# Two transformer-like blocks on one core: reordered weight splits, joint products, a shorter router, and the last expert pair's gates ahead of its neighbour's downs

**Profile.** The page is one execution under the profiler, slowest core; times in us unless marked ns, Lnnn a source line. Parts: engine busy times, 40 slices in busy tenths (PEclk is TensorE's granted clock), DMA queues, the critical chain, the costliest instruction groups (busy, mean ns, idle before and its releaser), DMA issues.

```text
span 1148.7 us, 17754 instructions
## 1 busy us (share of the span) xinstructions
PE 1099.5 (96%) x7038; PEld 803.4 (70%) x7038; DVE 648.0 (56%) x1342; ACT 395.6 (34%) x662; POOL 6.0 (1%) x21
## 2 busy tenths in 40 slices
PE   9899999999997999999999999999999999999994
PEld 5878778996897999999789995444444444443442
DVE  4899997726557899988898853222222222221213
ACT  5522326426454565556575321111111111111112
POOL 2000000000000000000000000000000000000000
PEclk9999999999999999999999989999999999999998
DMA  7444323544244666665453489999999999999993
GB/s 290 147 149 145 103 88 111 177 147 146 75 147 129 197 223 224 223 227 196 146 201 111 147 329 420 422 420 421 420 421 420 421 421 421 420 421 421 420 421 155
DMA packets 56550, 302.64 MB, mean 263 GB/s; under 512 B 6545, under 2 KB 7441, under 8 KB 31889
## 3 DMA queue, kind: packets, MB, share of 16 engines
q1 hardware_dynamic: 53712, 290.74, 66.2%
q10 hardware_dynamic: 2752, 10.72, 2.5%
HBM read 300.39 MB, written 1.05 MB: 262 GB/s over the span
## 4 chain that ended last, share of the span: by engine, by line
PE 77%; DMA 10%; DVE 9%; ACT 2%; issue 2%; SPq 0%; ACTq 0%; DVEq 0%
PE psum L1898 76%; DMA arena<-in_experts 5%; DMA sq<-in_experts 2%; DMA spare<-in_experts 2%; DVE arena L1076 2%; DVE arena L1079 2%; DVE w_low L1076 2%; ACT w_high L621 1%; PE psum L2575 0%; DVE x L1076 0%; DMA arena<-in_memT 0%; DVE h_low L1076 0%; DVE rt L1079 0%; DVE arena L1073 0%; ACT arena L857 0%
## 5 line engine op out<-in xcount | busy, mean ns | idle before, releaser
L1898 PE MATMUL psum<-arena 128*64 128x512 f32 (+5 forms) x1448 | 258.4, 450 | 8.8 <-DMA arena<-in_experts 2.6
L1898 PEld LDWEIGHTS psum<-arena 128*64 128x64 f32 (+2 forms) x1448 | 134.1, 161 | 133.9 <-issue 118.3
L1076 DVE TENSOR_TENSOR w_low<-ring,w_high 128x1024 fp32r<-128x1024 f32 x146 | 176.7, 1220 | 26.5 <-ACT w_high L621 26.2
L1898 PE MATMUL psum<-h_high,w_high 128*128 128x256 f32 x528 | 151.8, 288 | 8.3 <-DVE w_low L1076 4.8
L621 ACT CAST w_high<-ring 128x1024 fp32r<-128x1024 f32 x146 | 150.6, 1043 | 25.9 <-DMA ring<-in_stream 20.1
L1898 PE MATMUL psum<-h_low,w_high 128*128 128x256 f32 x528 | 149.0, 282 | 0.0
L1898 PE MATMUL psum<-h_high,w_low 128*128 128x256 f32 x528 | 148.9, 282 | 0.0
L1898 PE MATMUL psum<-y_high,w_high 128*128 128x256 f32 x480 | 137.2, 286 | 6.7 <-DVE y_low L1079 3.9
L1079 DVE SCALAR_TENSOR_TENSOR arena<-arena,psum 128x512 f32<-128x512 f32 (+1 forms) x44 | 29.1, 662 | 196.0 <-ACT arena L1026 188.9
L1898 PE MATMUL psum<-y_low,w_high 128*128 128x256 f32 x480 | 135.6, 282 | 0.0
L1898 PE MATMUL psum<-y_high,w_low 128*128 128x256 f32 x480 | 135.5, 282 | 0.0
(11 more groups left out here) (255 smaller groups left out, 1454.4 us busy)
## 6 DMA issues: line engine op xcount, KB each, us to landing
ring<-in_stream SPq DMA_DIRECT2D x180, 512.0 KB, 3.5
arena<-in_experts SPq DMA_DIRECT2D x88, 1024.0 KB, 26.3
parts<-in_experts SPq DMA_DIRECT2D x27, 1024.0 KB, 26.8
ring<-in_experts SPq DMA_DIRECT2D x27, 1024.0 KB, 26.5
spare<-in_experts SPq DMA_DIRECT2D x16, 1024.0 KB, 26.2
x<-in_experts SPq DMA_DIRECT2D x9, 1024.0 KB, 26.3
sq<-in_experts SPq DMA_DIRECT2D x8, 1024.0 KB, 26.5
h<-in_experts SPq DMA_DIRECT2D x8, 1024.0 KB, 26.4
```

The lines of the kernel that those rows point to most:

```text
L1076: return dve.tensor_tensor(o, a, b, op)
L1898: return pe.matmul(o, a, b, start=start, stop=stop, skip_group_check=True)
```

**Old kernel.**

- time, median of 3 runs (lowest to highest): 1153.62 us (1152.66 to 1155.85)
- the profiled execution: time, span: 1150.4 us, 1148.7 us
- TensorE matmul busy: 1099.5 us, 96%
- VectorE busy: 648.0 us, 56%
- ScalarE busy: 395.6 us, 34%
- DMA, mean over the span: 263 GB/s

**Task.**

```python
# first block, feed-forward layer; rms_norm divides by the root of the mean square over the 1024 channels
up = h @ w_up                                   # 1024 -> 2 * 2816
up = causal_conv3(up) + conv_b
f  = (gelu(gate) * val) @ w_down                # gate, val = the two halves of up
x  = x + rms_norm(f, gain)

# state-space branch: a linear recurrence with complex decay, per group and state
# second block, experts
hid = silu(xblk @ w_gate[e]) * (xblk @ w_up[e]) # 1024 -> 512
y  += weight * (hid @ w_down[e])                # 512 -> 1024, added back to the token's row
```

**Change tried.**

- In the opening stage the low parts of the weight units u, q, k and v are made earlier among VectorE's other work.
- In the state-space recurrence two products of 512 columns each become one of 1024, twice for each of the 16 tiles.
- Three of the norms let VectorE add the squares of the middle four tiles first, so that TensorE sums four tiles and not eight.
- In the feed-forward layer the first four units (gate and value of tiles 0 and 1) go tile row by tile row together, and the first two down units come one or two steps later (unit 0 between the gate and value units of tile 3).
- The router has 5 filler products in place of 12 and no copy of the weights and places for the first round.
- The last pair's gate and up products, with their loads, go ahead of the down products of the pair before it.

```diff
-DOWNS = {j: [j - 2] for j in range(2, FT - 2)}
+DOWNS = {j: [j - 2] for j in range(3, FT - 2)}
+BESIDE = {3: 0}
...
+GATES_AT = {p: PER_PAIR * p for p in range(PAIRS - 1)}
+GATES_AT[PAIRS - 1] = PER_PAIR * (PAIRS - 2) + 8
+DOWN_AT = {p: PER_PAIR * p + 8 for p in range(PAIRS - 2)}
+DOWN_AT.update({PAIRS - 2: LOADS - 8, PAIRS - 1: LOADS - 4})
...
             weights_low("u", 0)
             normed_split(0, h0h, h0l)
-            weights_low("u", 1)
+            weights_low("u", 2)
...
             weights_low("q", 0)
             norm_scale(1)
+            weights_low("q", 1)
...
+            weights_low("q", 2)
             link(dve.tensor_copy(powers[:, 0, 0], cos))
...
-                tt_(m1, bank, turned(j, 0), ALU.mult)
-                tt_(m2, bank, turned(j, 1), ALU.mult).then_inc(h_freed["dve"], 1)
+                tt_(mrot, both_ways(bank), turned(j), ALU.mult).then_inc(h_freed["dve"], 1)
...
+            def squares_added_between(norm):
+
+                for i in range(1, 3):
+                    dve.wait_ge(squares, 4 * (norm - 1) + i + 1)
+                    ins = tt_(sq[:, 0:2], sq[:, 0:2], sq[:, 2 * i:2 * i + 2], ALU.add)
...
-            for j in range(FT + 2):
+            first_ups = [(j, c) for j in range(2) for c in range(2)]
+            for j in range(2):
+                xb.claim(pe, ("up", j))
+            for k in range(KT):
+                if k == 6:
+                    pe.wait_ge(halved, 6)
+                    halved_sums(STAT, sq)
+                pe.wait_ge(xg_low_in, 8 + k + 1)
+                for j, c in first_ups:
+                    w_high, w_low = split_unit((("fg", "fv")[c], j))
+                    tile = slice(k * P, k * P + P)
+                    ins = mm_split(xb.bank(("up", j))[:, c * T:c * T + T], (w_high[:, tile], w_low[:, tile]),
+                                   (yh[:, k], yl[:, k]), k == 0 and c == 0, k == KT - 1)
+                    if k == KT - 1:
+                        ins.then_inc(used, 1)
...
-            for _ in range(12):
+            for _ in range(5):
                 mm(dbank[1][:, 0:P], ident[:], ones[:], True, True)
...
-            places(0)
             gather_matrix(0)
...
+                gates_and_ups(r, PAIRS - 1)
+                downs(r, PAIRS - 2)
+                hidden_turned(r, PAIRS - 1)
+                for c in range(2):
+                    pe.wait_ge(yg_low, total(r, 2 * PAIRS, 2 * PAIRS - 3 + c))
+                    scatter(c)
+                scatter_turned(r, PAIRS - 1)
+                downs(r, PAIRS - 1)
                 for c in range(2):
                     pe.wait_ge(yg_low, total(r, 2 * PAIRS, 2 * PAIRS - 1 + c))
                     scatter(c, True)
```

More of the change, by code:

```diff
@@ L54 @@
 UNITS += [("xq", i) for i in range(8)] + [("xo", i) for i in range(8)]
-DOWNS = {j: [j - 2] for j in range(2, FT - 2)}
+DOWNS = {j: [j - 2] for j in range(3, FT - 2)}
 DOWNS.update({FT - 1: [FT - 4, FT - 3], FT: [FT - 2], FT + 1: [FT - 1]})
+BESIDE = {3: 0}
 for i in range(FT + 2):
     if i < FT:
-        UNITS += [("fg", i), ("fv", i)]
+        UNITS += [("fg", i)] + [("dn", BESIDE[j]) for j in (i,) if j in BESIDE] + [("fv", i)]
     UNITS += [("dn", j) for j in DOWNS.get(i, ())]
@@ L83 @@
 LATE_RING = 6
+HIGHS = {0: (UNIT_AT["fg", 3] + 1, UNIT_AT["dn", 0] + 1), 1: (UNIT_AT["dn", 1] + 1, UNIT_AT["fg", 4] + 1)}
+LOWS = {0: (("fv", 2), ("fg", 3), ("dn", 0)), 1: (("fv", 3), ("dn", 1), ("fg", 4)), 2: (None, None, None)}
+for j in range(3, FT):
+    LOWS[j] = (("fv", j + 1) if j + 1 < FT else ("dn", FT - 3), ("dn", j - 1) if j < FT - 3 else None,
+               ("fg", j + 2) if j + 2 < FT else None)
+LOWS[FT - 2] = (("fv", FT - 1), ("dn", FT - 4), None)
+LOWS[FT - 1] = (("dn", FT - 3), ("dn", FT - 2), None)
 def high_slot(m):
@@ L676, in _ @@
             operand_high(h0h, h, KT)
+            weights_high(UNIT_AT["u", 3] + 1)
             act.wait_ge(ssm_args, 1)
@@ L1018, in gathered_lower, with gate_tanh, hidden_turned @@
                 ins.then_inc(xg_low, 1)
+            def gate_tanh(r, p):
+                act.wait_ge(expert_used, total(r, LOADS, GATES_AT[p] + KT))
+                if p or r is not None:
+                    act.wait_ge(hx_ready, total(r, PAIRS, p))
+                act.activation(gate_th, psum[4][:], ACT.Tanh, scale=0.5).then_inc(hid_th, 1)
+            def hidden_turned(r, p):
+                act.wait_ge(hT_done, total(r, PAIRS, p + 1))
+                act.copy(hT.rearrange("p f c -> p (f c)"), psum[4][:]).then_inc(hT_ready, 1)
@@ L1020, in experts_of_round, with weighed_high @@
+            def weighed_high(r, p):
+                act.wait_ge(scwT_ready, total(r, PAIRS, p + 1))
+                act.wait_ge(down_half, total(r, PAIRS, p + 1))
+                act.mul(ygh[:, 0:512], dbank[0][:], w_slot).then_inc(yg_high, 1)
+                act.wait_ge(expert_used, total(r, LOADS, DOWN_AT[p] + FE // P))
+                act.mul(ygh[:, 512:1024], dbank[1][:], w_slot).then_inc(yg_high, 1)
             def experts_of_round(r):
                 gathered_lower(r, 0)
[L1022 to L1035, removed]
@@ L1037, in _ @@
+                for p in range(PAIRS - 1):
+                    gate_tanh(r, p)
+                    gathered_lower(r, p + 1)
+                    hidden_turned(r, p)
+                    if p < PAIRS - 2:
+                        weighed_high(r, p)
+                gate_tanh(r, PAIRS - 1)
+                weighed_high(r, PAIRS - 2)
+                hidden_turned(r, PAIRS - 1)
+                weighed_high(r, PAIRS - 1)
             act.wait_ge(rounds_ready, 1)
@@ L1169, in squares_added @@
                 tt_(sq[:, 0:2], sq[:, 0:2], sq[:, 2:4], ALU.add).then_inc(halved, 1)
+            def squares_added_between(norm):
+                for i in range(1, 3):
+                    dve.wait_ge(squares, 4 * (norm - 1) + i + 1)
+                    ins = tt_(sq[:, 0:2], sq[:, 0:2], sq[:, 2 * i:2 * i + 2], ALU.add)
+                    if i == 1:
+                        link(ins)
+                ins.then_inc(halved, 1)
             def weights_low(key, i):
@@ L1243, in _ @@
                 if k == 5:
-                    weights_low("k", 3)
+                    weights_low("v", 0)
                 if k == 6:
-                    weights_low("v", 2)
+                    weights_low("v", 3)
                 tt_(a3, rot[:, 0, :, 0:w], sbb, ALU.mult)
@@ L1255, in _ @@
                     link(ts(powers[:, (k + 1) % 2, 1], ptmp[:, 2], 2.0, ALU.mult))
-                for key, i in {0: (("q", 1),), 1: (("q", 2),), 2: (("q", 3),), 3: (("k", 1),), 4: (("k", 2),),
-                               5: (("v", 1),), 6: (("v", 3),)}.get(k, ()):
+                for key, i in {0: (("q", 3),), 1: (("k", 0),), 2: (("k", 1),), 3: (("k", 2),), 4: (("k", 3),),
+                               5: (("v", 1),)}.get(k, ()):
                     weights_low(key, i)
@@ L1275, in output_matrices, with turned, both_ways @@
                         cb_[64 * g:64 * g + 64], ALU.mult, ALU.subtract).then_inc(ssm_ready, 1)
-            def turned(j, which):
-                return rot[:, which, j].unsqueeze(1).to_broadcast([P, 2, T])
+            def turned(j):
+                return rot[:, :, j].unsqueeze(2).to_broadcast([P, 2, 2, T])
+            def both_ways(v):
+                return v.unsqueeze(1).to_broadcast([P, 2, 2, T])
             def recurrence(j):
@@ L1412, in _ @@
             weights_low("out", 7)
+            squares_added_between(2)
             norm_scale(2)
@@ L1461, in _ @@
             link(dve.memset(up[:, :, :, 0:4], 0.0))
+            weights_low("fg", 1)
+            squares_added_between(4)
             weights_low("fv", 1)
@@ L1472, in scaled_up, with low_of @@
                     rb[:].unsqueeze(1).to_broadcast([P, 2, T]), ALU.mult).then_inc(x_freed["dve"], 1)
+            def low_of(unit):
+                if unit is not None:
+                    weights_low(*unit)
             squares_added(5)
@@ L1481, in _ @@
                     scaled_up(j)
[L1482 to L1485, removed]
+                low_of(LOWS[j][0])
                 dve.wait_ge(*xb.read(("up", j)))
@@ L1494, in _ @@
                 ins.then_inc(conv_g, 1)
[L1495 to L1498, removed]
+                low_of(LOWS[j][1])
                 dve.wait_ge(conv_g, j + 1)
@@ L1514, in _ @@
             weights_low("v2", 0)
[L1515 to L1520, removed]
+            squares_added_between(6)
             weights_low("v2", 1)
@@ L1833, in gathered_upper, with scatter_matrix, hidden, scatter_turned @@
                     ).then_inc(xg_high, 1)
+            def scatter_matrix(r, p):
+                if p or r is not None:
+                    dve.wait_ge(scwT_ready, total(r, PAIRS, p))
+                for e in range(2):
+                    for tt in range(TT):
+                        column = bass.ds(total(r, NE, 2 * p + e), 1)
+                        ins = ts(scw[:, tt, CAP * e:CAP * e + CAP], slots[:], rank[:, tt, column],
```

(200 more changed lines are left out.)

41 lines of the change are left out of this document (17 added, 24 removed).

**Forecast.** TensorE was taken to bound the kernel up to the experts, then their weight stream. Savings of 3.5 (feed-forward start), 2 (opening), 1.5 (tail) and 0.5 us (joint products, norms) sum to 7.5: 1153.6 to 1146 us, 1141 to 1150.5 in 8 of 10.

**Effect.** New time over old: 0.9928, so faster.

The changed kernel takes 1146.14 us, the median of 6 runs (1143.86 to 1148.06), beside 1154.38 us (1152.66 to 1157.1) for the kernel before. The ratio is 0.9928, with a 95% interval of 0.9915 to 0.9941: 8.2 us less. On another chip it was 1145.12 us beside 1154.61 us, ratio 0.9922 (0.9899 to 0.9945).

The account below looks back on a forecast made before the run.

Parts of the forecast that it names:

- the feed-forward start: Between 300 and 400 us: four units taken together fill most of TensorE's idle gap while normed tiles are made; 3.5 us.
- the opening: Opening stage: earlier low parts change the order but hardly the amount of VectorE's work; 2 us of 6.1 us idle.
- the joint products: State-space recurrence: they save VectorE time where TensorE is busy throughout; 0.5 us together with the norms.
- The norms: The norms' new sums of squares: they save a few tenths; 0.5 us together with the joint products.
- The tail: Last pair: its 2.23 us activation wait goes under the other pair's down products, a 0.78 us wait replaces it; 1.5 us.
- The router: Router: savings from fewer fillers and no copies lie under the running weight stream and should bring nothing.
- the stream: Experts' weight stream, 420 GB/s with DMA fully busy: microseconds saved ahead of its start bring the end forward one for one.
- The way to slower that was named: First four units hold four of six ring slots, stream and splits run dry, recurrence's tables delayed; about 1158 us, slower 0.04.

**Why the prediction was right in sum and wrong in its parts.**

The forecast was 1146 us and 1146.14 us was measured, but that the sum of 7.5 us came out is luck: 3.5 us too much for the feed-forward start made up for what was too little in the other parts.

**The main cause of the gain is the opening, and it was mis-sized.** The forecast gave the earlier low parts 2 us, from TensorE's idle time of 3.55 and 2.55 us between 20 and 100 us. In the trace of the changed kernel 3.8 us are won by 222 us: 2.9 us by the new order of the low parts, as the trace of that order alone shows, and 0.9 us by the joint products behind it (below). The way to that step is 200.7 to 202.7 us long in all six traces with the old order and 196.8 to 197.8 us in all five with the new. The times agree but are too coarse to rule out 2 us: the new order alone took 1150.13 us against 1152.11 us (0.9 to 4.0 us less), and the changed kernel with the old order put back 1150.35 us against 1145.12 us, 5 us more, with 3 us either way. The waits were sized well: idle time between 20 and 80 us fell from 6.10 to 3.78 us, so 2.3 us. What was missed stood in the same row as the idle time, a granted clock of 0.96 between 20 and 60 us. After TensorE had idled for 1.51 us between 42 and 44 us, its clock fell to one half, which cost 1.7 us; with the new order the clock stays at 1.00 there. The clock's two levels, 1.2 and 2.4 GHz, are those that the Trainium skill names ("TensorE: Matmul & The Clock Gate", section "What's actually happening"); the trace agrees, with products of 256 columns 0.21 us apart in this stretch and 0.12 us apart ahead of it. Not all of it need last: in three of the five traces with the new order 1.7 us go to a half clock after a wait of 2.40 us at 222 us; with the old order that happens in one of six.

**The feed-forward start was the step that failed.** The forecast gave it 3.5 us because four units taken together fill the gap in which the normed tiles are made. They do: the waits for these tiles fell from 3.9 to 0.9 us. (They are little more than half of the 7.5 us between 300 and 400 us; 2.8 us of the rest is a wait for a low part outside the gap.) But the next thing that TensorE needs is the hidden tile, and that comes at the end of a chain on VectorE and ScalarE (scaling, convolution, gelu, split) which began hardly earlier: its scaling comes behind all four units, at 356.77 us against 358.27 us, in an execution that was 0.7 us ahead before. With the new start alone TensorE waited 3.0 us for the hidden tile, the idle time between 300 and 400 us was 7.56 us against 7.50 us, and the kernel took 1152.78 us against 1153.44 us, ratio 0.9991 (0.9978 to 1.0004). Idle time was moved and not removed.

**The norms were worth more than "a few tenths".** In the mixer's norm TensorE had 32 one-column products at about 119 ns and now has 16, in a stretch in which it is never idle: 1.7 us less from the first square to the last. This is read from traces; the times do not resolve it, as the changed kernel with the old feed-forward start and the old sums was 2 us slower with 3 us either way. Such a product seems to cost what its weights do, which are 128 columns of squares: eight weight loads take 0.98 us in the trace. The Trainium skill says that the time of a weight load goes with its columns ("TensorE: Matmul & The Clock Gate", section "Step-by-step: what each phase is for"); that fits, and no run here loads fewer columns of squares.

**The tail was right in mechanism and a little small.** Forecast 1.5 us, measured 2.0 us from the last awaited weights to the end (23.17 to 21.17 us with this order alone; 1150.3 us against 1152.11 us, ratio 0.9979, 0.9966 to 0.9992). The forecast put a wait of 0.78 us in the place of the 2.23 us. It is 0.19 us, since the 0.66 us of turning the hidden rows now run while the other pair's rows are being scaled. A second gain was not in the forecast: in two of five traces with the old order the clock fell to half after the wait of 2.23 us, and the stretch took 24.5 us.

**The router was right, and so was the stream.** The forecast had time that is won ahead of the experts' stream reach the end one for one, and the router's savings vanish under it. From the issue of the stream's first load to the products on the last weights that TensorE waits for it is 454.9 to 456.7 us in all eleven traces, with the new router and the old, while the start itself moves from 660.2 to 671.9 us. And of the 1.32 us by which the first pair comes earlier, 0.31 us is left where TensorE waits for the stream at 1061 us.

**The joint products were judged by the kernel before alone.** They were to gain next to nothing, since TensorE is busy there throughout. In the kernel before it is. VectorE's time for the two kinds of products fell from 41.2 to 39.1 us. Behind the new opening order, with the separate products, TensorE waits 0.82 and 0.89 us at 176 us for a piece of VectorE's work between the steps of the recurrence; with the joint products it does not wait there. The change of time is too small to see: the changed kernel with the old router and the separate products took 1144.98 us against 1145.12 us, with 3 us either way. Put alone into the kernel before, the joint products and the shorter router made it slower, 1154.25 us against 1152.11 us (0.7 to 4.4 us), which was not forecast and stays open.

**The way to slower that was named** (the first four units hold the ring, and the stream runs dry) did not come: the waits for low parts between 300 and 400 us are 2.8 us with and without the new start.

The parts sum to 2.9 (opening), 0.9 (joint products), 1.7 (norms), 2.0 (tail) and about 0 (feed-forward start, router): 7.5 us, within the 6.8 to 9.8 us of the measured interval. What lies between this and 8.2 us is not resolved by these runs, and neither is how much of it is clock.

**What to carry to other kernels.**

Read the granted clock in the same row as the idle time: a short wait of TensorE that is followed by a stretch at half clock costs both, and here a reordering that removed the wait gave back both. Before counting on a filled gap, follow the chain to the next thing that TensorE will need; if that comes from another engine at an unchanged time, the gap moves there. A saving on an engine that nobody waits for can count once another saving brings its reader forward, so parts that are tried alone need not add up. Where an engine is never idle, count its smallest instructions too: a one-column product with its own 128-column weights took as long here as a product of 256 columns.

**What the runs showed of the hardware.**

- The same kernel spreads widely from run to run: 35 runs of the kernel before on one chip took 1148.2 to 1157.11 us. Span and mean granted clock of these runs go together (correlation -0.69, worked out from the 35 pairs; -0.39 and -0.49 in the 17 runs on each of two other chips). Span times one minus the granted clock, the time that the clock held back, averages 15.5 us there and 17.4 us in 17 runs on one of the others; the rest of the span is 1134.9 and 1135.4 us. So most of the 2.4 us between these two chips' means (1150.4 and 1152.8 us) is clock.
- On that other chip the changed kernel's runs lose 12.8 us to the clock on average and those with the old opening order 14.7 us. So by this measure 4.6 of the 8.7 us between the mean times of the kernel before and the changed one there are clock. Some of these losses lie where TensorE has nothing to do, at the end above all, so they are no sum of costs.
- One pair of traces was a poor measure of this change: the span fell by 2.5 us where the medians fell by 8.2 us, while half-clock stretches cost 6.8 us more in the changed kernel's trace, all of it ahead of the experts' stream. The stages had to be read one by one, each with its clock.
